# Stick-breaking attention: heads one after another, or two heads in one pipeline of twelve steps

### What is the reference?

```python
SEQ, HEAD_DIM, HEADS_SB, Q_BLOCK, DEPTH = 512, 64, 5, 128, 2

def stick_breaking_attention(q, k, v):
    ...
    def block(args):
        qb, bi = args
        qpos = bi * Q_BLOCK + jnp.arange(Q_BLOCK)
        z = jnp.einsum('bqhd,bkhd->bhqk', qb, k).astype(jnp.float32) * scale
        strict = kpos[None, :] < qpos[:, None]
        log_not = jnp.where(strict, jax.nn.log_sigmoid(-z), 0.0)
        after = lax.cumsum(log_not, axis=3, reverse=True) - log_not
        a = jnp.where(strict, jnp.exp(jax.nn.log_sigmoid(z) + after), 0.0)
        return jnp.einsum('bhqk,bkhd->bqhd', a.astype(v.dtype), v)
```

### Which lines change?

Heads 0 and 1 of a group go through a step together; the groups 2, 2 and 1 form one list of twelve steps. VectorE adds the softplus of later blocks into a running sum (`later`), so that one product with `negones` is left in a step. A group's products with values stand in the first step of the next group, those of the fox stage behind this stage's first scores, and this stage's last behind the first scores of the sparse attention (`lead`). A step emits half of its fill, the next step's scores, the other half, then its own sums. Some buffers lie elsewhere (`softplus_sum`, `stick_weights` and `neg_abs` exist per head). The diff, cut to its core:

```diff
-def pairs_pe(S, pe, Z, h0, p0, pairs, ident, fill, ready, depth=2):
+def pairs_pe(S, pe, Z, h0, p0, pairs, ident, fill, ready, depth=2, lead=None):
...
     scores(0)
+    if lead:
+        lead()
...
-    values(N - 1)
+    return lambda: values(N - 1)
...
-    z(0)
-    z(1)
-    for m in range(N):
...
-        if m + 2 < N:
-            z(m + 2)
-        if fill:
-            fill(m)
-        if n == 0 and e > 0:
-            values(e - 1)
-        pe.wait_ge(S.stk_sp, n0 + m + 1)
...
-        for j in range(i + 1, QB):
-            wj = SEQ - j * P
-            nc.tensor.matmul(bank[:, w - wj:w], S.negones[:, :], S.sp[:, sp_col(j, e):sp_col(j, e) + wj], start=False,
-                             stop=False, skip_group_check=True)
...
+STK_HEADS = ((0, 1), (0, 1), (0,))
...
+    def z(step):
+        for it in step:
+            if it.m >= QB:
+                pe.wait_ge(S.stk_a, a0 + it.m - QB + 1)
+        for it in step:
+            q, k = stk_rows(S, it)
+            nc.tensor.matmul(stk_bank(S, it), k[:, it.i * P:(it.i + 1) * P], q[:, it.i * P:SEQ], start=True, stop=True,
+                             skip_group_check=True).then_inc(S.stk_z, 1)
+
+    def values(g):
...
         for kt in range(QB):
+            for e in STK_HEADS[g]:
+                v = stk_v(S, V_SB + e * HD, g)(kt) if g < 2 else stk_v(S, V_S4, 0)(kt)
+                m = nc.tensor.matmul(S.X[2][half(e), kt * P:SEQ], v, stk_weights(S, e, kt), start=(kt == 0),
+                                     stop=(kt == QB - 1), skip_group_check=True)
         m.then_inc(S.stk_o, 1)
...
+    z(STK_STEPS[0])
+    last_of_fox()
+    pe.wait_ge(S.fox.out, L * 3 + 2)
+    for k, step in enumerate(STK_STEPS):
+        g, n = step[0].group, step[0].n
+        fill(g, 2 * n)
+        if k + 1 < len(STK_STEPS):
+            z(STK_STEPS[k + 1])
+        fill(g, 2 * n + 1)
+        if n == 0 and g > 0:
+            values(g - 1)
+        for it in step:
+            bank = stk_bank(S, it)
+            pe.wait_ge(S.stk_sp, a0 + it.m + 1)
+            nc.tensor.matmul(bank, S.con[:, C_TRI:C_TRI + P], stk_sums(S, it, it.i), start=False, stop=False,
+                             skip_group_check=True)
+            if n > 0:
+                if n > 1:
+                    pe.wait_ge(S.stk_later, (a0 + items_before(g)) // 2 + (n - 2) * len(step) + it.e + 1)
+                nc.tensor.matmul(bank[:, P:it.w], S.negones[:, :], stk_sums(S, it, it.i + 1), start=False, stop=False,
+                                 skip_group_check=True)
...
+    return lambda: values(STK_GROUPS - 1)
...
+    def parts(step):
...
+        for it in step:
+            dve.wait_ge(S.stk_z, a0 + it.m + 1)
+            nc.vector.tensor_scalar(stk_sums(S, it, it.i), stk_bank(S, it), 0.0, None, ALU.max)
         dve.drain()
+        for it in step:
+            nc.vector.scalar_tensor_tensor(out=stk_abs(S, it), in0=stk_sums(S, it, it.i), scalar=-2.0, in1=stk_bank(S, it),
+                                           op0=ALU.mult, op1=ALU.add).then_inc(S.stk_na, 1)
+
+    def later(step):
+        for it in step:
+            own = stk_sums(S, it, it.i)[:, P:it.w]
+            dve.wait_ge(S.stk_c, a0 + it.m + 1)
+            nc.vector.tensor_tensor(own, own, stk_sums(S, it, it.i + 1), ALU.add).then_inc(S.stk_later, 1)
...
+    parts(STK_STEPS[0])
+    for k, step in enumerate(STK_STEPS):
+        g, n = step[0].group, step[0].n
+        if k + 1 < len(STK_STEPS) and n > 0:
+            parts(STK_STEPS[k + 1])
+        between(g, n)
+        softplus(step)
+        if n in (2, 3):
+            later(STK_STEPS[k - 1])
+        if k + 1 < len(STK_STEPS) and n == 0:
+            parts(STK_STEPS[k + 1])
+        if n == 0 and g > 0:
+            output(g - 1)
+    output(STK_GROUPS - 1)
...
-            stk_dve(S, dve, (L * 5 + i * 2) * QB, L * 5 + i * 2, [(3 + i, e) for e in range(2)],
-                    lambda m: m % QB in (2, 3) and top_round(S, dve, m % QB - 2))
...
+            if g < 2:
+                top_round(S, dve, n % 2)
```

More of the change, by code:

```diff
@@ L137, in plan @@
     S.sacc = at("idx_sum", [P, 9 * P], F32, 100)
-    S.nz = [at(f"neg_abs{e}", [P, n], F32, kb) for e, n, kb in ((0, 3 * P, WK + 16.5), (1, SEQ, 128))]
+    S.nz = [at(f"neg_abs{e}", [P, P], F32, 146.75 + 0.5 * e) for e in range(2)]
     S.score = at("idx_score", [P, 9 * P], F32, 140)
@@ L156, in plan @@
     S.wk = [at(f"work{n}", [P, SEQ], F32, WK + 2 * n) for n in range(8)]
-    S.sp = at("softplus_sum", [P, 11 * P], F32, WK + 6)
-    S.stk_w = at("stick_weights", [P, 10 * P], F32, WK + 11.5)
+    S.sp = [at(f"softplus_sum{e}", [P, 11 * P], F32, kb) for e, kb in ((0, WK + 6), (1, WK))]
+    S.stk_w = [[at(f"stick_weights{e}_{i}", [P, SEQ - i * P], F32, kb) for i, kb in enumerate(places)]
+               for e, places in enumerate(((WK + 11.5, WK + 13.5, WK + 15, WK + 16), (128, WK + 16.5, 174, 175)))]
     S.c = at("log_f_sum", [P, SEQ], F32, WK + 16)
@@ L242, in plan @@
     S.stk_a = sem("stk_a")
+    S.stk_later = sem("stk_later")
     S.stk_o = sem("stk_o")
@@ L680, in otok, with __init__ @@
     return S.otok[:, t * SEQ:(t + 1) * SEQ]
-SB0 = [0, 4 * P, 7 * P, 9 * P]
[L686 to L696, removed]
-    nc = S.nc
[L700 to L713, removed]
+class Stick:
+    def __init__(self, m, k, group, n, e):
+        self.m, self.k, self.group, self.n, self.e = m, k, group, n, e
+        self.i = QB - 1 - n
+        self.w = (n + 1) * P
@@ new lines, with items_before, stk_sums @@
+STK_HEADS = ((0, 1), (0, 1), (0,))
+STK_STEPS = []
+for _g, _heads in enumerate(STK_HEADS):
+    for _n in range(QB):
+        _m = sum(len(step) for step in STK_STEPS)
+        STK_STEPS.append([Stick(_m + e, len(STK_STEPS), _g, _n, e) for e in _heads])
+STK_ITEMS = sum(len(step) for step in STK_STEPS)
+STK_GROUPS = len(STK_HEADS)
+SB0 = [0, 4 * P, 7 * P, 9 * P]
+def items_before(group, n=0):
+    return STK_STEPS[group * QB + n][0].m
+def stk_sums(S, it, i):
+    c = SB0[i] + (it.group % 2) * P if i == QB - 1 else SB0[i]
+    return S.sp[it.e][:, c:c + SEQ - i * P]
@@ new lines, in stk_weights, with stk_abs, stk_bank, stk_rows @@
+def stk_weights(S, e, i):
+    return S.stk_w[e][i][:, :]
+def stk_abs(S, it):
+    return S.nz[it.e][:, :] if it.n == 0 else stk_weights(S, it.e, it.i)
+def stk_bank(S, it):
+    return (S.X[0], S.X[1], S.X[3], S.ps[2])[it.m % QB][:, 0:it.w]
+def stk_rows(S, it):
+    q, k = (A_SQ + it.group, A_SK + it.group) if it.group < 2 else (A_S4D4Q, A_S4KDK)
+    return tile_rows(S, q, it.e), tile_rows(S, k, it.e)
+def stk_pe(S, pe, L, fill, last_of_fox):
+    nc = S.nc
+    a0 = L * STK_ITEMS
+    def z(step):
[7 more added lines that the diff above has]
+    def values(g):
+        pe.wait_ge(S.stk_a, a0 + (items_before(g + 1) if g + 1 < STK_GROUPS else STK_ITEMS))
+        pe.wait_ge(S.stk_oev, L * STK_GROUPS + g + 1)
@@ L714, in values @@
         for kt in range(QB):
-            w = SEQ - kt * P
-            m = nc.tensor.matmul(S.X[2][half(heads[e][3]), kt * P:SEQ], heads[e][2](kt), S.stk_w[:, SB0[kt]:SB0[kt] + w],
-                                 start=(kt == 0), stop=(kt == QB - 1), skip_group_check=True)
+            for e in STK_HEADS[g]:
+                v = stk_v(S, V_SB + e * HD, g)(kt) if g < 2 else stk_v(S, V_S4, 0)(kt)
+                m = nc.tensor.matmul(S.X[2][half(e), kt * P:SEQ], v, stk_weights(S, e, kt), start=(kt == 0),
+                                     stop=(kt == QB - 1), skip_group_check=True)
@@ L718, in values @@
         m.then_inc(S.stk_o, 1)
-    z(0)
-    z(1)
-    for m in range(N):
[L723 to L726, removed]
-        if m + 2 < N:
-            z(m + 2)
-        if fill:
-            fill(m)
-        if n == 0 and e > 0:
-            values(e - 1)
-        pe.wait_ge(S.stk_sp, n0 + m + 1)
-        nc.tensor.matmul(bank[:, 0:w], S.con[:, C_TRI:C_TRI + P], S.sp[:, sp_col(i, e):sp_col(i, e) + w], start=False,
-                         stop=False, skip_group_check=True)
-        for j in range(i + 1, QB):
-            wj = SEQ - j * P
-            nc.tensor.matmul(bank[:, w - wj:w], S.negones[:, :], S.sp[:, sp_col(j, e):sp_col(j, e) + wj], start=False,
-                             stop=False, skip_group_check=True)
-        nc.tensor.matmul(bank[:, 0:P], S.idb[:, :], S.strictb[:, :], start=False, stop=True,
-                         skip_group_check=True).then_inc(S.stk_c, 1)
@@ L742, in stk_pe @@
-    values(len(heads) - 1)
-def stk_act(S, act, n0, heads, after=None):
-    nc = S.nc
[L747 to L765, removed]
@@ L768, in stk_dve @@
-def stk_dve(S, dve, n0, h0, outs, between=None):
-    nc = S.nc
[L770 to L788, removed]
-        dve.drain()
[L790 to L811, removed]
@@ new lines, in stk_pe @@
+    z(STK_STEPS[0])
[19 more added lines that the diff above has]
+                                 skip_group_check=True)
+            nc.tensor.matmul(bank[:, 0:P], S.idb[:, :], S.strictb[:, :], start=False, stop=True,
```

(88 more changed lines are left out.)

### Where does the old version spend its time?

The page is one execution under the profiler, slowest core; times in us unless marked ns, Lnnn a source line. Parts: engine busy times, 40 slices in busy tenths (PEclk is TensorE's granted clock), DMA queues, the critical chain, the costliest instruction groups (busy, mean ns, idle before and its releaser), DMA issues.

```text
span 2757.3 us, 35837 instructions
## 1 busy us (share of the span) xinstructions
PE 2670.7 (97%) x12688; PEld 2034.4 (74%) x12688; DVE 1448.3 (53%) x2434; ACT 1143.9 (41%) x1984; POOL 1061.0 (38%) x430
## 2 busy tenths in 40 slices
PE   8999999999999999999999999999999999999998
PEld 6867666688888778676667888886787766887766
DVE  5237647463223252486374533233688764688764
ACT  2344445243223342454444332324336554337554
POOL 4332123344444334321133444453346622347612
PEclk9999999999999999999999999999999999999999
DMA  4221111233332222211122322232133211233211
GB/s 162 91 77 54 47 46 62 77 99 94 97 99 91 84 76 85 76 54 45 40 77 77 107 92 91 94 104 76 61 103 119 85 39 54 76 98 120 72 40 54
DMA packets 61322, 220.33 MB, mean 80 GB/s; under 512 B 6928, under 2 KB 7056, under 8 KB 61200
## 3 DMA queue, kind: packets, MB, share of 16 engines
q1 hardware_dynamic: 60624, 217.12, 24.5%
q10 hardware_dynamic: 576, 1.57, 0.2%
HBM read 216.57 MB, written 2.10 MB: 79 GB/s over the span
## 4 chain that ended last, share of the span: by engine, by line
PE 92%; DVE 3%; ACT 2%; POOL 1%; DVEq 1%; issue 1%; DMA 0%; ACTq 0%; SPq 0%
PE bank L387 25%; PE bank L389 24%; PE bank L388 24%; PE bank L501 3%; PE bank L528 3%; PE bank L514 2%; PE bank L850 1%; PE bank L716 1%; POOL w_lo L411 1%; PE bank L504 1%; PE bank L708 1%; PE bank L734 1%; PE bank L1033 1%; PE bank L738 1%; PE bank L997 1%
## 5 line engine op out<-in xcount | busy, mean ns | idle before, releaser
L411 POOL TENSOR_TENSOR w_lo<-w_raw,w_hi 128x1024 fp32r<-128x1024 f32 x404 | 1010.4, 2509 | 1666.8 <-ACT w_hi L396 1660.9
L387 PE MATMUL bank<-x_hi,w_hi 128*128 128x512 f32 x2112 | 872.7, 413 | 30.7 <-DVE x_lo L2324 11.0
L389 PE MATMUL bank<-x_hi,w_lo 128*128 128x512 f32 x2112 | 830.7, 393 | 0.0
L388 PE MATMUL bank<-x_lo,w_hi 128*128 128x512 f32 x2112 | 829.4, 393 | 0.0
L396 ACT ACTIVATE w_hi<-w_raw 128x1024 fp32r<-128x1024 f32 x400 | 419.5, 1055 | 437.9 <-PE bank L389 376.0
L387 PEld LDWEIGHTS bank<-x_hi,w_hi 128*128 128x128 f32 x2112 | 400.4, 190 | 147.4 <-issue 49.3
L389 PEld LDWEIGHTS bank<-x_hi,w_lo 128*128 128x128 f32 x2112 | 399.9, 189 | 86.5
L388 PEld LDWEIGHTS bank<-x_lo,w_hi 128*128 128x128 f32 x2112 | 401.4, 190 | 78.9 <-issue 7.2
L387 PE MATMUL bank<-rhs_hi,w_hi 128*128 128x512 f32 x624 | 245.9, 394 | 6.1 <-DVE rhs_lo L1472 6.1
L388 PE MATMUL bank<-rhs_lo,w_hi 128*128 128x512 f32 x624 | 244.2, 391 | 0.0
L389 PE MATMUL bank<-rhs_hi,w_lo 128*128 128x512 f32 x624 | 243.9, 391 | 0.0
(11 more groups left out here) (391 smaller groups left out, 3257.7 us busy)
## 6 DMA issues: line engine op xcount, KB each, us to landing
w_raw<-w SPq DMA_DIRECT2D x404, 512.0 KB, 3.5
ln_in<-x SPq DMA_DIRECT2D x4, 512.0 KB, 7.4
out<-residual SPq DMA_DIRECT2D x8, 256.0 KB, 2.2
p_raw<-p ACTq DMA_DIRECT2D x2, 512.0 KB, 3.6
constants<-con SPq DMA_DIRECT2D x1, 455.0 KB, 10.3
cos<-cos SPq DMA_DIRECT2D x1, 256.0 KB, 10.4
sin<-sin SPq DMA_DIRECT2D x1, 256.0 KB, 10.2
params_b<-prm_b ACTq DMA_DIRECT2D x1, 256.0 KB, 3.7
```

The source lines that it names most:

```text
L387: nc.tensor.matmul(out, wh, xh, start=first, stop=False)
L388: nc.tensor.matmul(out, wh, xl, start=False, stop=False)
L389: S.last = nc.tensor.matmul(out, wl, xh, start=False, stop=last)
L411: S.nc.gpsimd.tensor_tensor(S.wl[s][:, :], S.raw[s][:, :], S.wh[s][:, :].bitcast(F32), ALU.subtract).then_inc(S.lo_ready[s], 1)
```

### How long did it take before?

| what | before |
|---|---|
| profiled execution, its own time | 2759.12 us |
| its span in the profile | 2757.3 us |
| TensorE (PE) busy | 2670.7 us, 97% |
| VectorE, ScalarE, GpSimd busy | 53%, 41%, 38% |
| stick-breaking stage, first layer: first score product to the next stage's first product | 287.5 to 382.1 us |
| PE busy in 287.5-321, 321-355, 355-383 us | 33.50 of 33.5, 31.58 of 34, 26.47 of 28 us |
| VectorE busy in the same | 20.89, 20.73, 9.35 us |
| granted TensorE clock there | 1.00 |
| PE's waits in 275-395 us, by what ended them | stick_weights 2.1 us (3 times), softplus_sum 1.7 us (2 times) |

### Did it help?

Run time went up by 0.82%.

With the change the kernel takes 2781.72 us (median of 4 runs, 2779.71 to 2782.12) against 2758.88 us before: a ratio of 1.0082, 95% interval 1.0065 to 1.0099. It is 22.8 us slower. The profiled execution took 2779.71 us, its span is 2777.9 us.

What follows compares the result with a forecast made beforehand. TensorE was taken to bound the stick-breaking stage; per layer 14.8 us of work and perhaps 10 of waits saved, against about 20 us of stalls, net 5 us, 10 in all: 2748 us, range 2730 to 2763.

Steps and rivals of the forecast that it cites:

- The products saved: TensorE, stick-breaking stage, per layer: pairing heads saves 4.3 us of scores, two times 2.37 of values; softplus sums on VectorE 4.3.
- The last values fill a wait at the next stage's start: Start of the stage after stick-breaking: the moved last values fill a wait there, saving 1.5 us per layer.
- 12 us of hand-overs and short waits: First layer's stick-breaking stage: 95 us less about 83 us of products; perhaps 10 of these 12 us go.
- Three steps of each pair stall 2 to 4 us: Paired steps: TensorE waits for softplus behind VectorE's passes and top-k; with the running sum about 20 us per layer.
- A stall costs its own length: Paired steps: stalls counted at 2 to 4 us each, with nothing added for what follows a stall.
- The way to the slower side that the prediction named: Stick-breaking stage: old 12 us don't shrink, paired steps stall in full; 5 us longer per layer, 2769 us; slower 0.14.

### Why was the prediction wrong?

The main cause: in three of four steps of a group, VectorE passes over the next step's scores and does its share of top-k before it finishes the softplus that TensorE waits for; in the step looked at it even stood idle for 3.46 us until those scores came, with the inputs of that softplus complete. TensorE's waits for softplus grew from 1.7 to 16.8 us in the first layer by it. Putting the softplus ahead of those passes, with everything else as changed, takes the kernel from 2781.72 to 2728.19 us, from 22.8 us slower than before the change to some 30 us faster. The change as made thus pays 53.5 us for an order; without that price it gains about 30.

The prediction was 10 us faster, 2748 us; the kernel became 22.8 us slower. Point by point, per layer:

- *The products saved: 13.3 us (scores 4.3, values 4.7, sums of softplus 4.3).* Right. Two heads' scores of 512 columns take 1.13 us where one head's took 1.12, two heads' values 2.37 us where one's took 2.37. The Trainium skill, TensorEngine Tiling, Key Properties, says that tiles work independently. The trace agrees, by these numbers, for halves of the rows and halves of the columns. With the softplus first, the stage takes 15.2 us less than before the change, 1.9 us beyond the 13.3.
- *The last values fill a wait at the next stage's start, 1.5 us.* Wrong. Before the change there were two waits at that place, 0.7 us for the last weights and 1.2 us for the first exponentials; after it there is one of 1.8 us. VectorE copies the values' result out ahead of the row maximum of the next stage's first scores, so the exponential that the second scores wait for comes after the values in any case: from the start of that copy to the second scores it takes 1.8 us in both kernels (382.24 to 384.01, 392.93 to 394.70). This is read from the traces; a kernel with the copy behind the row maximum wasn't tried.
- *Of 12 us of hand-overs and short waits perhaps 10 go.* This step failed. When the order is mended, only 1.9 us beyond the products come back, and TensorE's waits for weights and softplus in the old stage were only 3.8 us. The 12 us had been worked out as the stage less its products by their spacing. The rest of them stays when the order is mended, so it wasn't waiting that this pipeline could remove; what it consists of no run measured.
- *Three steps of each pair stall 2 to 4 us, about 20 us in all.* Right in place and close in size: the six steps of the pairs wait 1.6 to 3.5 us for softplus, 15.3 us in all, and the single head's steps, which had not been counted, 0.5 and 1.1 us; 1.3 us for weights and 0.2 us for the running sum come on top.
- *A stall costs its own length.* This step failed: the prediction put nothing for what follows a stall. Behind five of the waits TensorE's granted clock fell to 0.58 to 0.68 over stretches of 4 to 5 us, the fill's products standing 0.43 us apart instead of 0.23: the lower of its two levels, 1.2 GHz, for most of the stretch. By length and clock that is an estimate of 8.4 us in the first layer, and of 9.3 in the second. With the waits filled by products that nobody reads, the clock was 1.00 in the stage and the kernel took 2765.37 us, 16.4 us less. The Trainium skill, TensorE: Matmul & The Clock Gate, Part 1, says that the throttled state is the default and that activity releases it. In this the trace agrees, with 0.68 behind an idle wait and 1.00 behind the same wait filled; behind two other idle waits, of 1.57 us and, in the second layer, 2.37 us, it stayed at 1.00.

So the sum per layer was forecast as -14.8 - 10 + 20 = -5 us, and came out (first layer) as -13.3 - 1.9 + 26.9 = +11.7 us. The 26.9 us are the whole price of the order, as the kernel with the softplus first shows it: 16.1 us of waits (18.3 us, less the 2.2 us for weights that are left there), 8.4 us of clock, and 2.4 us that no single row shows. Of the miss, some 8 us are the old 12 us that stayed, 7 the price of the order, the clock above all, and 1.5 the last values. The way to the slower side that the prediction named, all of the old 12 us staying, was nearly what happened; it gave 2769 us, and the lower clock, which it left out, is more than the rest of the way to 2782.

That the length of the chain decides, and not VectorE's load, is shown by moving the top-k alone behind the softplus: the first layer's waits for it fall from 16.8 to 7.4 us, the clock stays at 1.00, and the kernel takes 2747.43 us with the same work.

### What carries over to other kernels?

Where two engines hand work to and fro, look at what an engine that works in order does between the arrival of the other's new work and the result that the other waits for; put the awaited result first, above all where the engine would otherwise stand idle for the new work with the result unfinished. Time that is left when an engine's products are taken off its stage isn't all slack to be won: of 12 us here 1.9 came back at most, and the waits that the trace named were 3.8. A wait of TensorE can cost more than its length, through the clock: here 8.4 us behind 16.8 us of waits; check the granted clock in the stretch after each wait.

### What did the runs show of the hardware that was not expected?

Two products on separate halves of the rows, or of the columns, cost no more than one in float32: two heads' scores 1.13 us against 1.12, two heads' values 2.37 us against 2.37.

The clock's fall isn't fixed by the length of one wait: the same wait of 2.4 us in the first group was followed by fill products 0.43 us apart in the first layer, while in the second layer (TensorE's timeline, columns as above) the product of sums and the fill behind it ran at the usual pace (granted clock 1.00 from 1264.9 to 1268.7 us):

```profile
1264.91 0.70 PE L780 MATMUL bank<-softplus_sum,constants 128*128 128x256 f32 x2 [2.37 <-DVE softplus_sum L851]
...
1266.46 0.48 PE L389 MATMUL bank<-x_hi,w_hi 128*128 128x512 f32 x1
1267.24 0.40 PE L389 MATMUL bank<-x_hi,w_hi 128*128 128x512 f32 x1
```

And waits up to 2.0 us, left with the top-k behind the softplus, lowered no clock at all, while in the kernel after one of 1.9 us, the third of its group, did. The wait of 1.81 us ahead of the sparse attention's second scores, which stands in every kernel with the change, lowered the clock only where ScalarE, too, took its weights first, there in both layers (from the second to the third scores 5.5 us instead of 3.9). What decides it no run here shows.
